# Key slots of the second cross attention's memory moved into two layer norms, slots beside the attentions spread over all their steps, two groups of operations reordered

## The diff under test

Four things are changed. The first two slots of `xk1` are multiplied inside the two layer norms, one in each (`xk1a`, `xk1b`), between the operations of the norm; for this ScalarE and GpSimd make a high and a low copy of the memory in each, and the results go to device memory and come back before the second cross attention. The other two (`xk1c`) take the place of the first two after the compression. The slots beside an attention are spread over all its 32 steps: three beside `fox`, two beside `ns`, one beside `nw`. In the compression ScalarE and VectorE split the next weight slots before they round the memory, not after. On GpSimd the filling of zeros and the bias of `fox` come ahead of the load of modulation slot 14, not of slot 10.

```diff
+_PIECES = {"xk1a": ("xk1", 0), "xk1b": ("xk1", 1), "xk1c": ("xk1", 2)}
                       ("k", 4, SLOT), ("v", 4, SLOT), ("wouta", 4, SLOT), ("woutb", 4, SLOT),
-                      ("ffin", 16, SLOT), ("ffout", 16, SLOT)]
+                      ("xk1a", 1, SLOT), ("ffin", 16, SLOT), ("ffout", 16, SLOT), ("xk1b", 1, SLOT)]
           + _FFN(0, 1) + [("pool", 1, SLOT)] + _XATTN(0) + _FFN(0, 2)
           + _FFN(1, 1) + [("nq", 4, SLOT), ("nkc", 1, SLOT), ("nvs", 1, SLOT),
                           ("nvc", 1, SLOT), ("nvw", 1, SLOT), ("nks", 1, SLOT),
                           ("ng", 1, 384), ("nkw", 1, SLOT), ("cmpk", 2, SLOT),
-                          ("cmpv", 2, SLOT)] + _XMEM(1) + [("no", 4, SLOT)] + _XATTN(1) + _FFN(1, 2))
+                          ("cmpv", 2, SLOT), ("xk1c", 2, SLOT), ("xv1", 4, SLOT), ("no", 4, SLOT)] + _XATTN(1) + _FFN(1, 2))
...
-                        "ns": [("xk1", 2), ("xk1", 3), ("xv1", 0)], "nw": [("xv1", 1), ("xv1", 2)]}
+                        "ns": [("xv1", 0), ("xv1", 1)], "nw": [("xv1", 2)]}
+
+        def turn_starts(attention_name):
+
+            count = len(beside_slots[attention_name])
+            return [2 * H * k // count for k in range(count + 1)]
+
+        def turn_of(attention_name, step):
+
+            starts = turn_starts(attention_name)
+            for turn in range(len(starts) - 1):
+                if starts[turn] <= step < starts[turn + 1]:
+                    return turn, step - starts[turn], starts[turn + 1] - starts[turn]
+            return None, 0, 0
+
+        def quarters(attention_name, step, first):
+
+            turn, part, steps = turn_of(attention_name, step)
+            return turn, [k for k in range(4) if turn is not None and part == steps * (first + k) // 8]
...
+                turn, part, steps = turn_of(attention_name, at_)
+                if turn is None:
                     return
                 name, slot = beside_slots[attention_name][turn]
                 s, tokens_first = st[name], name == "xv1"
-                n, j, each = s.n0 + slot, s.j0 + slot, 2 * KC // SHARE
+                n, j = s.n0 + slot, s.j0 + slot
                 if part == 0:
                     slot_begins(s, slot, j, 0, 4)
+                if ready and at_ == 0:
+                    pe.wait_ge(q(ready), nth(ready, KC))
                 wh = w_hi[n % RING][:, :].rearrange("p (k c) -> p k c", k=KC)
                 wl = w_lo[n % RING][:, :].rearrange("p (k c) -> p k c", k=KC)
-                for both in range(part * each, (part + 1) * each):
+                for both in range(part * 2 * KC // steps, (part + 1) * 2 * KC // steps):
...
+            def filling(name, turn):
+
+                s = st[name]
+                wh = w_hi[s.n0 % RING][:, :].rearrange("p (k f c) -> p k f c", k=KC, f=2)
+                wl = w_lo[s.n0 % RING][:, :].rearrange("p (k f c) -> p k f c", k=KC, f=2)
+                done = [0]
+
+                def triples(count):
+                    if done[0] == 0:
+                        slot_begins(s, 0, s.j0, 0, 4)
+                        pe.wait_ge(q("m1.lo"), KC * (turn + 1))
+                    for both in range(done[0], done[0] + count):
+                        f, k = divmod(both, KC)
+                        last = mm3(G[s.j0 % 2][:, f * S:(f + 1) * S], wh[:, k, f, :], wl[:, k, f, :],
+                                   m1h[turn][:, k, :], m1l[turn][:, k, :], k == 0, k == KC - 1)
+                    done[0] += count
+                    if done[0] == 2 * KC:
+                        last.then_inc(s_mm, 1)
+
+                return triples
+
+            def moments(name, s, nf, tiles, fill):
...
+                fill(2)
...
+                fill(1)
...
                 two.then_inc(q(name + ".s2"), 1)
+                fill(3)
                 pe.wait_ge(q(name + ".rt"), nth(name + ".rt", 1))
                 for t in range(2):
                     last = mm(O[0][:, t * P:(t + 1) * P], bc(dev[:, 4 + t:5 + t], [P, P]), ident[:], start=True, stop=True)
                 last.then_inc(q(name + ".rb"), 1)
+                fill(2 * KC - 6)
...
-            moments("wout", s, 2, 4)
+            moments("wout", s, 2, 4, filling("xk1a", 0))
...
-            moments("ffout", st["ffout"], 1, 6)
+            moments("ffout", st["ffout"], 1, 6, filling("xk1b", 1))
...
+                turn, parts = quarters(attention_name, u, 0)
+                for part in parts:
...
+            def memory_hi(turn):
+                for ft in range(KC):
+                    for dst in (m1h[turn][:, ft, :], m1f[turn][:, ft, :]):
+                        last = act_(dst, memN[:, ft, :], ACT.Copy, scale=pc("mem", 8 + ft))
+                    last.then_inc(q("m1.hi"), 1)
+
+            def layer_norm(name, s, after, nf, per, tiles, fill, turn):
+                memory_hi(turn)
...
+                        splits_to(fill.n0 + AHEAD)
...
+                    if ft == 5:
+                        result(fill, 0)
+                        act_(k1[turn][:], tiles2(G[fill.j0 % 2]), ACT.Copy).then_inc(s_ev[fill.j0 % 2], 1)
...
-            for ft in range(KC):
-                act_(x_hi[:, ft, :], memN[:, ft, :], ACT.Copy, scale=pc("mem", 8 + ft)).then_inc(q("mem1.hi"), 1)
             for b, name in enumerate(("cmpk", "cmpv")):
                 s = st[name]
                 for slot in range(2):
                     splits_to(s.n0 + slot + AHEAD)
+                if b == 0:
+                    for ft in range(KC):
+                        act_(x_hi[:, ft, :], memN[:, ft, :], ACT.Copy, scale=pc("mem", 8 + ft)).then_inc(q("mem1.hi"), 1)
...
+                ends = [start + 1 for start in turn_starts("fox")[1:]]
+                if step in ends:
+                    gated_update(st["wouta"], ends.index(step), 2, 1, 16)
+                if step in (1, 4, 7, 10):
+                    modulation_half(18 + step // 6, step // 3 % 2)
...
+                def next_split(part):
+                    n = fill.n0 + AHEAD
+                    c = slice(part * SLOT // 4, (part + 1) * SLOT // 4)
+                    if part == 0:
+                        dve.wait_ge(s_hi, n + 1)
+                    last = v.tensor_tensor(w_lo[n % RING][:, c], raw[n % RING][:, c], w_hi[n % RING][:, c].bitcast(F32),
+                                           ALU.subtract)
+                    if part == 3:
+                        last.then_inc(s_lo, 1)
+                        at[0] += 1
...
                 centred(1)
+                next_split(0)
                 dve.wait_ge(q(name + ".dev"), nth(name + ".dev", 1))
                 v.reciprocal(dev[:, 4:6], dev[:, 2:4]).then_inc(q(name + ".rt"), 1)
                 centred(2)
...
+                next_split(2)
+                next_split(3)
...
+            splits_over(st["cmpk"])
             for ft in range(KC):
                 dve.wait_ge(q("mem1.hi"), ft + 1)
                 v.scalar_tensor_tensor(x_lo[:, ft, :], memN[:, ft, :], pc("mem", 8 + ft), x_hi[:, ft, :].bitcast(F32),
                                        ALU.mult, ALU.subtract).then_inc(q("mem1.lo"), 1)
-            for name in ("cmpk", "cmpv"):
-                splits_over(st[name])
-            splits_to(st["xk1"].n0 + AHEAD)
+            splits_over(st["cmpv"])
...
-                if k == MOD_FIRST + 2:
+                if k == MOD_FIRST + 6:
                     zeros("fox", kz[0], kz[1])
                     attention_bias()
                 load_modulation(k)
...
+            def memory_lo(turn):
+
+                for ft in range(KC):
+                    pool.wait_ge(q("m1.hi"), KC * turn + ft + 1)
+                    g_.tensor_tensor(m1l[turn][:, ft, :], m1f[turn][:, ft, :], m1h[turn][:, ft, :].bitcast(F32), ALU.subtract)\
+                        .then_inc(q("m1.lo"), 1)
+
+            def memory_keys_out(turn, fill):
+
+                taken(pool, fill.j0)
+                g_.dma_start(mem_k1[turn], k1[turn][:]).then_inc(q("k1_out"), 16)
+
+            memory_lo(0)
             moments("wout", st["woutb"], 2, 4)
+            memory_keys_out(0, st["xk1a"])
...
+            pool.wait_ge(q("ada"), MOD_SLOTS)
+            memory_lo(1)
             moments("ffout", st["ffout"], 1, 6)
             squares("ln2")
+            memory_keys_out(1, st["xk1b"])
...
+            pool.wait_ge(s_mm, st["f1out1"].n0 + 16)
+            pool.wait_ge(q("k1_out"), 32)
+            for turn in range(2):
+                g_.dma_start(Xk[:, 2 * turn:2 * turn + 2, :], mem_k1[turn]).then_inc(q("k1_back"), 16)
...
```

More of the change, by code:

```diff
@@ L118, in __init__ @@
         self.name, self.slots, self.size, self.n0, self.j0 = name, slots, size, n0, j0
+        self.source, self.first = _PIECES.get(name, (name, 0))
 def plan():
@@ L134, in build @@
     mem_kv = nc.dram_tensor("mem_kv", (2, P, KC * S), F32).ap()
+    mem_k1 = nc.dram_tensor("mem_k1", (2, P, 2 * S), F32).ap()
     ctx = ExitStack()
@@ L217, in build @@
         HG = place("HG", [P, 2, 60], F32, 10)
```

(69 more changed lines are left out.)

14 lines of the change are left out of this document (3 added, 11 removed).

## What the kernel has to compute

```python
def first_block(x, c, w_ada, ...):
        mod = jnp.einsum('bd,de->be', c_act, w_ada[l]) + b_ada[l]
        sh1, sc1, g1, sh2, sc2, g2 = [m[:, None, :] for m in jnp.split(mod, 6, axis=-1)]
        h = x * (1.0 + sc1) + sh1
        y = hybrid_mixer(h, w_in[l], ...)
        x = layer_norm(DEEPNORM_ALPHA * x + (1.0 + g1) * y, ln1_g[l], ln1_b[l])
        h = x * (1.0 + sc2) + sh2
        ff = jnp.einsum('bsf,fd->bsd', jnp.square(jax.nn.relu(jnp.einsum('bsd,df->bsf', h, w_ff_in[l]))), w_ff_out[l])
        x = layer_norm(DEEPNORM_ALPHA * x + (1.0 + g2) * ff, ln2_g[l], ln2_b[l])

def second_block(x, mem, ...):
    for i in range(DEPTH_2):
        x = x + 0.5 * swiglu_ffn(rms_norm_2(x, ffn1_norm[i]), ffn1_w_in[i], ffn1_w_out[i])
        # the mixer is pool_mixer in layer 0 and nsa_mixer in layer 1
        x = x + y
        x = x + memory_cross_attention(rms_norm_2(x, xattn_norm[i]), rms_norm_2(mem, mem_norm[i]),
                                       xattn_w_q[i], xattn_w_kv[i], xattn_w_o[i])
        x = x + 0.5 * swiglu_ffn(rms_norm_2(x, ffn2_norm[i]), ffn2_w_in[i], ffn2_w_out[i])

def memory_cross_attention(h, mem_n, w_q, w_kv, w_o):
    q = (h @ w_q).astype(F32).reshape(B, S, Hx, dh) * dh ** -0.5
    k, v = jnp.split((mem_n @ w_kv).astype(F32), 2, axis=-1)
    k = k.reshape(B, N, Hx, dh)
    v = v.reshape(B, N, Hx, dh)
    p = jax.nn.softmax(jnp.einsum('bqhd,bkhd->bhqk', q, k), axis=-1)
    o = jnp.einsum('bhqk,bkhd->bqhd', p, v).reshape(B, S, D)
    return o.astype(h.dtype) @ w_o
```

## Baseline

| | |
|---|---|
| median of three runs | 1722.0 us |
| the profiled execution | 1720.76 us, span 1719.0 us |
| TensorE (PE) busy | 1619.9 us, 94% |
| VectorE (DVE) busy | 1068.8 us, 62% |
| ScalarE (ACT) busy | 817.5 us, 48% |
| GpSimd (POOL) busy | 153.2 us, 9% |
| mean granted clock of TensorE | 0.98 |

### Its profile

One profiled execution on the slowest core, in us unless ns is written; L12 is line 12 of the kernel. 1 busy time (PEld: TensorE's weight loads), 2 busy tenths in 40 slices (PEclk: granted clock), 3 DMA queues, 4 the chain that ended last, 5 costly groups with the idle time before them and its releaser, 6 DMA issues.

```text
span 1719.0 us, 31590 instructions
## 1 busy us (share of the span) xinstructions
PE 1619.9 (94%) x12986; PEld 1585.8 (92%) x12986; DVE 1068.8 (62%) x1557; ACT 817.5 (48%) x1154; POOL 153.2 (9%) x213
## 2 busy tenths in 40 slices
PE   4898789899998999999999999999989899999998
PEld 4898788899998999998999999999988789899998
DVE  7686497777645666565666556565555666666653
ACT  4444535555534444463544444444464445354442
POOL 2002200200002500010100000001100102010000
PEclk9999989999999999999999999999989999999999
DMA  9552583445554444552554455545542213254543
GB/s 379 185 195 99 189 319 129 148 172 198 193 174 144 172 171 165 184 214 99 176 192 165 167 206 187 181 156 192 196 172 99 75 50 132 97 187 174 187 155 123
DMA packets 44516, 292.08 MB, mean 170 GB/s; under 512 B 5104, under 2 KB 6400, under 8 KB 14848
## 3 DMA queue, kind: packets, MB, share of 16 engines
q1 hardware_dynamic: 40896, 265.49, 43.7%
q0 software_dynamic: 3520, 25.18, 3.8%
HBM read 287.49 MB, written 3.15 MB: 169 GB/s over the span
## 4 chain that ended last, share of the span: by engine, by line
PE 69%; DVE 6%; ACT 5%; issue 1%; POOL 0%; DVEq 0%; ACTq 0%; POOLq 0%
PE G L408 21%; PE G L410 21%; PE G L409 21%; DVE w_lo L1388 3%; ACT w_hi L907 2%; PE O L571 1%; PE L L867 1%; PE T L557 1%; DVE X L1509 1%; PE L L760 1%; ACT x_hi L984 1%; ACT T L986 1%; DVE x_lo L1492 0%; ACT Pr L976 0%; DVE R L1406 0%
## 5 line engine op out<-in xcount | busy, mean ns | idle before, releaser
L1388 DVE TENSOR_TENSOR w_lo<-raw,w_hi 128x2048 fp32r<-128x2048 f32 (+2 forms) x259 | 546.5, 2113 | 228.0 <-ACT w_hi L907 227.7
L408 PE MATMUL G<-x_hi,w_hi 128*128 128x256 f32 x2208 | 635.6, 288 | 27.4 <-DVE w_lo L1388 20.4
L409 PE MATMUL G<-x_lo,w_hi 128*128 128x256 f32 x2208 | 629.9, 285 | 0.0
L410 PE MATMUL G<-x_hi,w_lo 128*128 128x256 f32 x2208 | 629.5, 285 | 0.0
L907 ACT ACTIVATE w_hi<-raw 128x2048 fp32r<-128x2048 f32 (+2 forms) x259 | 455.9, 1763 | 133.3 <-DMA raw<-w_ffout 45.0
L408 PEld LDWEIGHTS G<-x_hi,w_hi 128*128 128x128 f32 x2208 | 429.3, 194 | 31.8 <-DVE w_lo L1388 22.2
L409 PEld LDWEIGHTS G<-x_lo,w_hi 128*128 128x128 f32 x2208 | 429.3, 194 | 0.1
L410 PEld LDWEIGHTS G<-x_hi,w_lo 128*128 128x128 f32 x2208 | 429.0, 194 | 0.0
L408 PE MATMUL G<-hid_hi,w_hi 128*128 128x256 f32 x1280 | 363.5, 284 | 1.2 <-DVE hid_lo L1420 1.2
L410 PE MATMUL G<-hid_hi,w_lo 128*128 128x256 f32 x1280 | 360.9, 282 | 0.0
L409 PE MATMUL G<-hid_lo,w_hi 128*128 128x256 f32 x1280 | 360.6, 282 | 0.0
(11 more groups left out here) (374 smaller groups left out, 1741.5 us busy)
## 6 DMA issues: line engine op xcount, KB each, us to landing
raw<-w_f1in SPq DMA_DIRECT2D x44, 1024.0 KB, 4.8
raw<-w_f2in SPq DMA_DIRECT2D x44, 1024.0 KB, 4.8
raw<-w_f1out SPq DMA_DIRECT2D x32, 704.0 KB, 4.1
raw<-w_f2out SPq DMA_DIRECT2D x32, 704.0 KB, 4.0
raw<-w_ffin SPq DMA_DIRECT2D x16, 1024.0 KB, 4.8
raw<-w_ffout SPq DMA_DIRECT2D x16, 1024.0 KB, 4.8
mod_x<-w_ada POOLq DMA_DIRECT2D x12, 1024.0 KB, 7.3
raw<-w_xk SPq DMA_DIRECT2D x8, 1024.0 KB, 6.5
```

What stands on the lines that cost most here:

```text
L408: mm(out, l_hi, r_hi, start=start, stop=False)
L409: mm(out, l_hi, r_lo, start=False, stop=False)
L410: return mm(out, l_lo, r_hi, start=False, stop=stop)
L1388: v.tensor_tensor(w_lo[b][:, 0:s.size], raw[b][:, 0:s.size], w_hi[b][:, 0:s.size].bitcast(F32), ALU.subtract).then_inc(s_lo, 1)
```

## Expected

TensorE was taken to bound the kernel nearly everywhere, so only its idle and lower-clock time could be won. 12 + 4 + 2 + 1 + 3 - 5 = 17 us less gave 1705 us, 8 times in 10 between 1694 and 1713 us.

## Timing with the edit

About level: a run takes 0.29% less time than it did.

The changed kernel takes 1718.8 us, the median of ten runs (1714.99 to 1723.53); the kernel before took 1723.3 us in as many. The ratio is 0.9971, 95% interval 0.9959 to 0.9983, so the change is faster by 5 us, 0.3%. The forecast was 1705 us.

What follows compares the result with a forecast made beforehand.

Steps and rivals of the forecast that it cites:

- The early stall: Before the first attention: modulation loads issued ahead of GpSimd's zeros remove VectorE's 18.5 us and TensorE's 12.8 us waits; 12 us less.
- The cost of the layer norms: In both norms: extra work in the norm's chain and ScalarE's roundings delaying splits cost 5 us, about 1 first, 4 second.
- The attentions of the second layer (`ns`, `nw`): One triple a step in ns takes 1.30 us, 41.6 us instead of 45.9: 4 us less; nw 2 us less.
- The first attention: In fox, which keeps its three slots: 1 us less.
- The compression: Rounding the memory (3.31 us) put behind the split that TensorE waits for saves about 3 us.
- The other side: Half-empty steps lower the clock through ns and nw, delayed splits stall both norms: 1727 us; slower by over 0.2%: 0.02.

## Review

### Why the forecast of 1705 us missed

**The main cause.** The change is worth 5 us instead of the forecast 17, and most of what is missing is the price of the slots in the two layer norms: 13.8 us where 5 were counted. One line of the change gains about 15 us. With the order of GpSimd's loads changed alone, and nothing else, the kernel took 1709.1 us (ratio 0.9908 to the kernel before, interval 0.9894 to 0.9923) against 1718.8 us (0.9971) for the whole change. With the whole change but no slots in the norms it took 1713.4 us (0.9932, interval 0.9918 to 0.9947). So the norm slots lose 6.7 us of the 11 that lie between one line and the whole change: stage by stage they cost 13.8 us around the norms and returned 8.6 us in the two attentions that have one slot fewer each. The other 4 us go with the spreading and the new order; there the intervals overlap a little.

**The early stall: right, and undersized.** The forecast took 12 us for the modulation loads that come ahead of the zeros, less than the 12.8 us wait and its clock, for fear of the DMA engines. Between the load of modulation slot 8 and the first attention the trace shows 13.8 us less (86.3 to 72.5, with the clock at 1.00 in place of 0.92), and the change of order alone gave 15.3 us in all. The stretch behind did move 333 to 343 GB/s, but with the order changed alone no wait for a modulation slot was longer than 2.4 us.

**The cost of the layer norms: right in kind, a third of its size.** This is the step that failed most. The forecast counted 5 us: 1 in the first norm and 4 in the second. Measured against the same kernel without these slots it was 13.8 us. It had seen that ScalarE's sixteen copies of the memory (6.4 us) delay the next weight split, but gave that and the copy of the result 4 us together in one norm only. With the copies moved behind the first splits the kernel took 1711.7 us (0.9933), and the stage at the start of `ffout` fell from 15.9 to 10.8 us: 5.1 us for the place of the copies alone. In the first norm the same delay goes a longer way: ScalarE's split is late, VectorE does its splits and updates of X in order, GpSimd sums X for the mean, and TensorE waits 3.6 us for the sums instead of 1.7. The first row is the changed kernel, the second the kernel before; then the stretch of the wait and the one behind it in the changed kernel (busy time and instructions of TensorE, its weight loads, VectorE, ScalarE and GpSimd, the granted clock, the DMA share and GB/s):

```profile
PE L L516 <- POOL acc L2133: 3.6, 1, 3.6
```

```profile
PE L L490 <- POOL acc L2053: 1.7, 1, 1.7
```

```profile
332.00:337.00 5.00, 1.44 (x13) 1.24 (x11) 3.42 (x4) 0.00 (x0) 4.43 (x4) 1.00 0.50 195
337.00:342.00 5.00, 5.00 (x28) 4.95 (x29) 2.74 (x8) 1.41 (x4) 2.59 (x4) 0.66 0.01 3
```

The wait is followed by a stretch at the lower clock. So of the 4.2 us that this stage cost against the kernel without slots, 1.9 us are the longer wait and about 1.8 us the clock (0.96 in the stage against 1.00), which the forecast did not count for the norms' own stages. Moving the copies, and then taking GpSimd's subtractions away (1710.3 us), recovered 0.6 and 0.9 us. The rest is read from the traces and was not taken apart by a run of its own. Inside the norms the quarter splits, the fill matmuls and the copy of the result cost 1.9 us in the first and 2.4 us in the second; the forecast had about 1 us for the first. The clock helps there: it stands at 1.00 behind the first variance with the slot and at 0.74 without.

**The attentions of the second layer (`ns`, `nw`): the step right, the sizes off both ways.** Two steps with one triple (the three matmuls of a weight tile) each were forecast at 2.60 us and took 2.61 us. `ns` fell by 2.4 us (forecast 4) and `nw` by 5.3 us (forecast 2), 7.7 us instead of 6 together, so the sum is close in part by luck. In `ns` the missing part is the clock, 0.96 against 1.00: about 1.7 us. For `nw` the forecast's own count of steps, carried through, gives nearly 4 us and not 2 (8 pairs of 3.07 and 8 of 2.26 are 42.6 us, and 32 steps halfway between 1.13 and 1.30 are 38.9). But the gain comes from having one slot fewer, not from the spreading. With three slots spread over all 32 steps `ns` took 47.8 us against 46.0 on 24 steps, a difference that its clock accounts for, and `nw` with two 45.7 against 46.7.

**The first attention: wrong sign.** 1 us less was forecast and 2.8 us more measured. The forecast took the mean of one and a half triples a step. The uneven pair, one triple and two, takes 2.97 us, hardly less than the even pair with four (3.07), and the eight steps that had been empty (2.26 us a pair) are all filled now. Yet with these slots back on eight steps each the kernel took 1720.4 us (0.9972), no less. What did cost is twofold. With only the loads moved this attention is already 1.6 us longer, with the same 3.3 us of waits and a clock of 0.96 instead of 1.00. The remaining 1.2 us stay open between two causes. One is the uneven pairs. The other is VectorE's modulation and update steps, which the change placed elsewhere beside the attention: in the kernel with the slots back on eight steps they still stand at their new places, and it takes 48.1 us for this attention against 46.6 with only the loads moved, at the same clock.

**The compression: no gain in place of 3 us.** The weight split that TensorE waited for did come earlier, but the rounding of the memory and the splits of the key slots now come later, and a wait of 5.8 us became two of 2.6 us. In all five kernels with the new order these waits sum to 4.8 to 5.4 us. The stage took 81.8 us against 81.6, and 78.6 to 82.9 us in the others. This spread is the clock (0.93 to 0.88): with its estimated cost (the length times what it lacks to 1.00) taken off, all seven kernels lie between 73.0 and 73.6 us. The forecast moved one operation ahead and did not follow those that it passed.

**The other side** named in the forecast, a lower clock through `ns` and `nw`, came in part and did not decide. In `ns` the clock was 0.96 in every kernel with spread slots and 1.00 in both without; in `nw` it was 0.90 before and after. Both attentions got shorter all the same. The stalls in both norms that it also named did come.

### What to carry to other kernels

Before work is put into an idle stretch of the busiest engine, price what must be prepared for it on the other engines, in their program order: here 5.7 us of matmuls (48 at 0.119 us) fitted the gap, and the place of 6.4 us of copies ahead of a weight split alone cost 5.1 us. A load that is issued by an engine with other work in front of it is worth looking for first: one line gave 15 us. Before a stage that became 2 or 3 us longer is explained by its code, its granted clock in both traces should be read. When parts of a change act in different stages, run the part with the clearest wait behind it alone, since the rest may be hiding it.

### What the runs showed of the hardware

GpSimd's subtractions and VectorE slowed each other. At the first norm eight of them took 6.3 us in the changed kernel, at the pace at which ScalarE made their inputs and with no weight split of VectorE beside them, and 10.2 us in the kernel with the copies moved, where two weight splits ran beside them. VectorE's operations on 128 x 8 and 128 x 16 numbers went from 0.17 to up to 0.76 us beside them; those two weight splits took 2.28 and 2.29 us, as without them. VectorE's timeline in the changed kernel, and then in the kernel without the subtractions:

```profile
321.92 0.76 DVE L1449 TENSOR_SCALAR mod<-mod 128x16 f32<-128x16 f32 x1
322.71 0.76 DVE L1850 TENSOR_TENSOR ln_mod<-par,mod 128x8 f32<-128x8 f32 x1
```

```profile
316.53 0.17 DVE L1851 TENSOR_TENSOR ln_mod<-par,mod 128x8 f32<-128x8 f32 x1
316.73 0.17 DVE L1852 TENSOR_TENSOR ln_mod<-par,mod 128x8 f32<-128x8 f32 x1
```

The Trainium skill, page "SBUF — State Buffer", section "SBUF: two separate sides", says that the port pair which VectorE and GpSimd share is an exclusive lock, so that the later of two operations waits for the whole of the other one; for VectorE this holds of operations in a two-port mode, or with two inputs in SBUF beside a GpSimd operation that reads SBUF. Both sides agree with that here. The short operations are held for up to 0.59 us, less than GpSimd takes for one operation of this size (0.73 to 0.74 us for its additions), and GpSimd loses 3.9 us beside two splits of 2.29 us. The cost was small: about 1 us in the stage, and no difference in the kernel's time that stands clear of noise (0.9926 against 0.9933).

Single executions of the changed kernel differ by up to 8.5 us (1714.99 to 1723.53), with the mean granted clock between 0.979 and 0.983. For differences of a few microseconds the stages of a trace, each with its clock, told more than its end.
